# First block's mixing stage: two value projections ahead of the third chunk's transposes, in place of behind them

**Profiler page.** The page is one execution under the profiler, slowest core; times in us unless marked ns, Lnnn a source line. Parts: engine busy times, 40 slices in busy tenths (PEclk is TensorE's granted clock), DMA queues, the critical chain, the costliest instruction groups (busy, mean ns, idle before and its releaser), DMA issues. The chain is left out here.

```text
span 2269.5 us, 34606 instructions
## 1 busy us (share of the span) xinstructions
PE 2107.5 (93%) x13268; PEld 1620.5 (71%) x13268; DVE 841.1 (37%) x2060; ACT 476.4 (21%) x1190; POOL 64.7 (3%) x84
## 2 busy tenths in 40 slices
PE   8989989888998989878999999999999998999998
PEld 6767765455777766545767778888868677788887
DVE  3464254335464345325363333211124523221112
ACT  1323321113323421103223221100012242201000
POOL 0230000000230000000000000000000000000000
PEclk9989989999999999999999999999999999999999
DMA  7321469996331379998541434444444332343441
GB/s 237 103 80 39 187 288 375 424 425 238 125 95 39 129 304 375 424 425 306 150 158 38 149 112 149 149 149 148 148 99 158 112 138 86 111 178 119 148 148 56
DMA packets 159158, 415.32 MB, mean 183 GB/s; under 512 B 36914, under 2 KB 50460, under 8 KB 135468
## 3 DMA queue, kind: packets, MB, share of 16 engines
q1 hardware_dynamic: 159020, 413.44, 49.2%
HBM read 407.56 MB, written 1.05 MB: 180 GB/s over the span
## 5 line engine op out<-in xcount | busy, mean ns | idle before, releaser
L2388 PE MATMUL bank<-hT,W 128*128 128x256 f32 x1408 | 320.3, 383 | 8.9 <-ACT b_gates L2557 5.0
L2388 PEld LDWEIGHTS bank<-hT,W 128*128 128x128 f32 x1408 | 264.5, 191 | 51.4 <-issue 14.7
L280 PE MATMUL bank<-hT,W 128*128 128x272 f32 (+1 forms) x1056 | 263.8, 407 | 6.2 <-ACT hT L1125 3.6
L280 PEld LDWEIGHTS bank<-hT,W 128*128 128x128 f32 (+1 forms) x1056 | 203.5, 196 | 56.6 <-issue 11.4
L3427 PE MATMUL bank<-hT,W 128*128 128x256 f32 x1024 | 223.6, 379 | 0.0
L3441 PE MATMUL bank<-u_hid,W 128*128 128x256 f32 x1024 | 223.3, 379 | 0.0
L3427 PEld LDWEIGHTS bank<-hT,W 128*128 128x128 f32 x1024 | 194.6, 190 | 27.3 <-issue 1.0
L3441 PEld LDWEIGHTS bank<-u_hid,W 128*128 128x128 f32 x1024 | 194.6, 190 | 26.5
L1621 PE MATMUL bank<-W,e_hs 128*32 128x256 f32 x1664 | 105.7, 413 | 29.0 <-DMA W<-in_w 25.1
L3507 DVE TENSOR_TENSOR hT<-hT,bank 128x256 f32<-128x256 f32 x128 | 53.9, 421 | 166.5 <-PE bank L3441 166.5
L1621 PEld LDWEIGHTS bank<-W,e_hs 128*32 128x32 f32 x1664 | 56.6, 119 | 79.7 <-DMA W<-in_w 29.8
(11 more groups left out here) (606 smaller groups left out, 2603.1 us busy)
## 6 DMA issues: line engine op xcount, KB each, us to landing
W<-in_w SPq DMA_DIRECT2D x104, 1024.0 KB, 16.6
W<-in_w_in SPq DMA_DIRECT2D x38, 2048.0 KB, 8.6
e_Wd<-in_w SPq DMA_DIRECT2D x56, 1024.0 KB, 13.8
W<-in_w_up SPq DMA_DIRECT2D x16, 2048.0 KB, 9.2
W<-in_w_down SPq DMA_DIRECT2D x16, 2048.0 KB, 7.7
e_w_ahead<-in_w SPq DMA_DIRECT2D x20, 1024.0 KB, 13.6
W<-in_w_out SPq DMA_DIRECT2D x8, 2048.0 KB, 8.0
e_Wd<-in_w SPq DMA_DIRECT2D x16, 512.0 KB, 10.5
```

Of the source, the lines that this page charges most:

```text
L280: mm = nc.tensor.matmul(bank[0:rows, 0:T], w[:, k, c0:c0 + rows], m.hT[:, k, :], start=(k == 0), stop=(k == KT - 1))
L2388: mm = nc.tensor.matmul(o[0:n, 0:S2], w[:, k, a:a + n], m.hT[:, k, :], start=(k == 0), stop=(k == KT - 1))
```

**Old kernel.**

| | us |
|---|---|
| time, median of three (lowest to highest) | 2268.73 (2266.28 to 2269.72) |
| the profiled execution: its time, its span | 2271.4, 2269.5 |
| TensorE busy in the span | 2107.5 (93%) |
| VectorE, ScalarE busy | 841.1 (37%), 476.4 (21%) |
| first layer: TensorE waits ahead of L486, L528, L499, L850, L509 | 1.18, 0.78, 0.89, 1.04, 2.39 |
| second layer: the same waits | 1.52, 0.78, 0.36, 1.04, 2.39 |
| one projection of 16 matmuls 128x272 at full clock | 3.93 |

**Reference program.**

```python
SPLIT_SIZES = (DN_KEY, DN_KEY, DN_VAL, DN_VAL, DN_HEADS, DN_HEADS,
               SA_W, SA_W, SA_W, IDX_HEADS * IDX_DH, IDX_DH, IDX_HEADS)
...
for l in range(DEPTH):
    proj = h @ w_in[l]
    dq, dk, dv, dz, db, da, sq, sk, sv, iq, ik, iw = jnp.split(proj, SPLIT_POINTS, axis=-1)
    o_dn = deltanet_group(dq, dk, dv, dz, db, da, conv_w[l], a_log[l], dt_bias[l], dn_norm_g[l])
    o_sa = dsa_group(sq, sk, sv, iq, ik, iw, cos, sin, cos_i, sin_i, k_top)
    mix = jnp.concatenate([o_dn, o_sa.astype(o_dn.dtype)], axis=-1) @ w_out[l]
```

```python
    score = jnp.einsum('bqhs,bqh->bqs', rel, wib)
    ...
    _, sel = lax.top_k(score, k_top)
    ...
    p = jax.nn.softmax(logits, axis=-1)
    return jnp.einsum('bhqk,bqkhd->bqhd', p.astype(v.dtype), v_sel)
```

**Change tried.** Seven planned times are changed, for both layers. On TensorE the order near the change was: gates (L486, L487), score products (L831), an inversion step of the second chunk (L528, L532), transposes (L492, L494), value 1, L518, L499 and L501, two logit pairs (L850), value 2, two more pairs with L528 and L532 between them, L509, value 3, L518, then the three transposes of the values among steps of the delta rule. After the change it is: gates, value 1, L831, L528 and L532, L492 and L494, value 2, L518, L499 and L501, two logit pairs, value 3, the same steps as before up to L509, then directly the first transpose of the values. The second and third transposes of the values move forward by a place or two as well, and `z` 0 keeps its time. ScalarE's copies follow: value 1 and 2 are copied ahead of the logits, value 3 where value 2 stood or a little later, and the three `sv` copies stand 2, 2 and 1 planned units earlier among the exponentials of the first attention tile.

```diff
@@ -152,7 +152,7 @@
     if n < 27:
         return 52.2 if n == 14 else 56.0 + 4.0 * (n - 15)
     if n < 34:
-        return (111.0, 115.0, 119.0, 123.0, 127.0, 129.0, 131.0)[n - 27]
+        return (104.5, 108.5, 115.0, 121.0, 125.0, 128.0, 131.0)[n - 27]
     return 150.0 + 8.0 * (n - 34)
```

**Estimate beforehand.** TensorE, 93% busy, was taken to wait for VectorE's scoring and ranking in the changed stretch. Twice 2.5 us, or 5, less 0.2 for holes gave 2268.73 + 4.8 = 2273.5 us, range 2265 to 2279.

**After the run.** Change in run time: +0.22%.

| | before | changed |
|---|---|---|
| time, median (lowest to highest), us | 2269.35 (2262.81 to 2278.67), 22 runs | 2275.07 (2269.17 to 2278.28), 22 runs |
| ratio to before, 95% interval | | 1.0022 (1.0013 to 1.0031) |
| the profiled execution: time, span, us | 2271.4, 2269.5 | 2278.2, 2276.4 |
| TensorE busy in the span, us | 2107.5 | 2114.3 |
| first layer: start of the third chunk's gates (L486) | 147.50 | 150.72 |

The changed kernel is 0.22% slower, about 5.0 us (0.0022 x 2269). The two spans differ by 6.9 us, but 3.22 us of that are there before the first changed instruction: the gates start at 150.72 in place of 147.50, with the same instructions in the same order ahead of them. In the traces of all eight executions that this study profiled the first layer's gates start anywhere from 145.89 to 150.72 us, in no relation to what was changed.

What follows compares the result with a forecast made beforehand.

Steps and rivals of the forecast that it cites:

- Value 1 delays VectorE's ranking through ScalarE's queue: Third chunk: value 1 ahead of L831, which VectorE's ranking needs, makes ranking, maxima and L509 about 5.9 us later.
- Value 1 was put at 6 to 6.5 us for half clock: Behind the gates: value 1, 3.96 us at full clock, estimated at 6 to 6.5 us with granted clock 0.50.
- The 0.6: Ahead of the ranking: later small products, then at full clock, give some 0.6 us back.
- Value 3 leaves a gap that absorbs part of it: Behind L509: value 3's late copy held the exponentials 3.2 us after the maxima; without it they start 2.9 later.
- `z` 0 was forecast 2.5 us late in each layer: Start of `z` 0: from 187.71 to near 190.2, about 2.5 us late; second layer the same, 5 us in all.
- the copy that the forecast named: ScalarE's copy of the second values' transpose, two planned units earlier among the exponentials; `z` 0 waits for it at 187.71.
- Everything behind `z` 0 keeps the delay: Behind `z` 0: TensorE is dense and keeps the 2.5 us; 0.2 taken off for holes that may absorb it.
- The rival that the clock alone would decide it: Full clock through value 1: ranking shifts under 3.9 us, TensorE saves about 2 us per layer, 2264.5 us; chance faster 0.18.
- The other rival: Among the exponentials: the values' earlier transposes and copies cost the time, 5 us above the kernel before; no chance given.

**Why the prediction was right, and where its terms were off.**

The forecast was slower by 4.8 us with 2273.5 us; measured were 2275.07 us against 2269.35, slower by 0.22% (0.13 to 0.31%), and 0.17% (0.06 to 0.28%) in a second set of runs. The main cause is the place of the first moved projection (value 1) ahead of the last score products (L831) of the second ranking tile. With only that pair swapped back, and everything else as changed, the kernel took 2263.71 us, 0.27% (0.16 to 0.38%) less than before: one exchange of neighbours is worth about 11 us, more than the whole slowdown. The steps can be followed as distances behind the start of the third chunk's gates (L486), in us, first layer and second layer; each kernel but the last was traced twice:

| | before | before, second trace | changed | changed, second trace | changed, pair swapped back |
|---|---|---|---|---|---|
| end of the ranking's row maxima (L981) | 31.40, 31.04 | 31.40, 31.05 | 35.73, 35.42 | 35.70, 35.28 | 31.41, 31.05 |
| first exponential (L942) | 34.64, 32.84 | 33.18, 32.69 | 35.80, 35.48 | 35.77, 35.35 | 31.48, 31.11 |
| start of L509 | 25.89, 25.52 | 25.88, 25.53 | 30.22, 31.77 | 30.19, 29.77 | 25.89, 25.53 |
| start of `z` 0 | 40.21, 38.40 | 38.74, 38.25 | 40.35, 40.04 | 40.32, 39.90 | 36.03, 36.08 |

1. **Value 1 delays VectorE's ranking through ScalarE's queue. Right.** ScalarE waited 9.10 us for the copy of the score products where it had waited 4.77, and VectorE 4.43 us for the score behind it. The maxima come 4.2 to 4.4 us later in all four layers, and with the pair swapped back they are where they were. The exponential of the third chunk's decay (L606) had its input from VectorE at 154.79, and started only at 159.56, since it stands behind that copy. The Trainium skill, "PSUM — Partial Sum Buffer", section "Engine vs sequencer instructions", says that the queues of ScalarE and VectorE are strictly first in, first out; this trace agrees, with those 4.8 us of a ready instruction behind one that was not. How much of the cost comes through the ranking, and how much through the third chunk's decay, no run separates.

2. **Value 1 was put at 6 to 6.5 us for half clock; too long.** It took 5.08, 5.12, 5.06 and 5.00 us in the four layers traced. The granted clock over it was 0.75 in the first, where in the kernel before the same 5 us behind the gates had been at 0.50 throughout. The forecast took the upper end of its own estimate, less 0.6 us for small products that would then run at full clock, and so had the maxima and L509 5.9 us late. The 0.6 was right: in the first layer the score products themselves took 0.73 us for 1.28. They started 4.87 us later, and the copy behind them 4.32. L509 started 4.2 to 4.3 us later in three layers and 6.3 in the fourth, where a value 3 of 6.69 us stood ahead of it.

3. **Value 3 leaves a gap that absorbs part of it. Right in kind, with two sizes that cancelled.** The forecast took 5.9 us of delay, less the 3.2 us by which the exponentials had stood behind the maxima, as 2.9 us for both layers. But the 3.2 us are those of the first layer of one trace, where value 3 took 6.57 us; in the second layer of the same trace they are 1.8, and in the second trace 1.8 and 1.6. So the exponentials start 1.2 us later in that first layer and 2.6 or 2.7 in the other three, close to 2.9 by luck: in these three the delay and the gap were both put 1.4 to 1.7 us too large. With value 3 alone moved ahead of L509 the two stages (third chunk's gates to output projection) shrank by 5.5 us against the first trace of before and 3.8 against the second, and the kernel by 0.09% (-0.03 to 0.21%).

4. **`z` 0 was forecast 2.5 us late in each layer; that term is twice too large.** It is 0.14 and 1.64 us late in the first pair of traces, 1.6 and 1.7 in the second: 1.3 us on average, some 1.0 less than the exponentials, where the forecast took off 0.4. It no longer waits for the copy that the forecast named, but starts right behind L861, which waits 0.60 us for the short tile's softmax on VectorE.

5. **Everything behind `z` 0 keeps the delay. Right.** From `z` 0 to the output projection it is 63.36 us before and 63.39 after.

6. **The sum came out near, but not from its own terms; that is luck.** From the third chunk's gates to the output projection the two layers' mixing stages together take 2.6 us more (mean of two pairs of traces, 207.1 against 204.5 us), all of it idle time of TensorE, whose busy time in them is 182.2 us in both; the whole kernel is 5.0 us slower (3.0 to 7.0), or 3.9 (1.4 to 6.4) in the second set. The remaining 1.3 to 2.4 us lie outside them, in work that the change does not touch. The part behind the second layer's stage is longer in both pairs, by 1.8 and 2.1 us (1500.1 and 1500.5 against 1498.3 and 1498.4), with TensorE busy 4.2 and 3.0 us longer in it for the same matmuls, as if more of them had run at half clock. But over all eight traces this part takes from 1496.0 to 1500.5 us, and the shortest is that of the kernel with value 1 alone moved, so whether the change causes it stays open; the mean granted clock of all runs is 0.976 for before and for changed. The same gap shows in other kernels. The swap shortens the stages by 6.2 us against the mean of the two changed traces and the kernel by some 11, though its traced execution, of 2271.01 us, was the slowest of its twelve; value 1 moved alone, with all else as before, lengthens them by 4.9 us against the first trace of before, but the kernel by 0.04% (-0.08 to 0.16%) only. So the price of value 1's place is shown in the stages with and without the other moves, and in the whole kernel only with them.

The rival that the clock alone would decide it, by staying full through value 1, fell in that form: it was granted 0.75 over value 1. But the clock is a large part of how the places are paid for. Of the 6.3 us between the stages of the first trace of the changed kernel and those with the pair swapped back, 4.0 are busy time of TensorE for the same work, and 2.3 are waits; against the second trace it is 2.3 and 3.8. The other rival, that the earlier transposes and copies of the values cost the time, found no support: with them put back the kernel took 2272.31 us, not distinguishable from changed or from before, and its stages were 1.3 us longer. A cost of some us outside the stages is not excluded by that time, but the kernel with the pair swapped back has these transposes in their earlier places and is faster than before.

**What to carry to other kernels.**

Before filler work is moved forward into an engine's queue, look at what small instruction it pushes back, and who waits for that one. Here four short matmuls (L831, 0.7 to 1.3 us), whose results ScalarE copies for the long serial chain on VectorE, stood behind a filler of 5 us. The filler placed directly behind them gives the same filling without the delay, and turned a loss of 5 us into a gain of 6. When a wait disappears from one line of the profile, add up the idle time of the whole stage and its length from a fixed landmark, since single waits move about.

**What the runs showed of the hardware that was not expected.**

Which work ran at half clock changed with small differences of order. A wait of 2.39 us ahead of L509 was followed by a value projection of 6.57 us in the kernel before (mean granted clock 0.59); with value 1 alone moved, waits of 4.29 and 1.21 us stood ahead of L518 and L499. The busy time by stretch in that kernel, over these two and over value 3 behind L509 (length, PE, PEld, DVE, ACT, POOL, granted clock, DMA):

```profile
163.65:169.63 5.98, 4.77 (x33) 4.36 (x33) 5.32 (x16) 0.00 (x0) 0.00 (x0) 0.51 0.01 3
178.81:182.74 3.93, 3.93 (x22) 3.02 (x20) 3.49 (x5) 0.38 (x1) 0.00 (x0) 1.00 0.00 0
```

The clock was 0.51 over the first, and the value projection ran at 1.00 in 3.93 us. So here a wait cost less than it seems where the slow stretch behind it covered other waits, and more where a dense projection stood there.

The same instructions also meet the half clock differently from execution to execution: the kernel before ran its value projection behind L509 in 6.57 and 5.34 us in one execution and in 5.13 and 4.97 in the other. The Trainium skill, "TensorE: Matmul & The Clock Gate", section "What's actually happening", says that the point of the transition depends on when the work arrives and differs from run to run; these traces agree, with 6.57 and 5.13 us for the first layer's projection, at a mean granted clock of 0.59 and 0.76, behind the same wait of 2.39 us. An effect of 2 us per layer is not to be read from the span of one pair of traces.
